# Reordering one scan stage: outputs ahead of taps and inputs, double-buffered staging, rotation tables formed earlier and read back

## What was changed

TensorE's order in the loop becomes `transposed(i + 2)`, `outputs(i)`, `taps(i + 2)`, `inputs(i + 2)`. The staged matrix `bst` gets two buffers and is staged one step earlier. The rotation tables are no longer formed on GpSimd in the scan: VectorE forms them in the first MLP (two at each of two down tiles of the first half, four more between the up tiles of the second half), GpSimd's queue writes them to a DRAM tensor, and the scan's SyncE queue reads them back. VectorE's order in the scan stays.

```diff
 # first MLP, GpSimd
+                if j == 0 and S is not None:
+                    for i in range(KT):
+                        eng.wait_ge(turn_ready, 2 * i + 2)
+                        for k in range(2):
+                            eng.dma_start(S.turns[i, k], (turn_pairs[i % 2])[k]).then_inc(turn_out[i % 2], 16)
 # first MLP, VectorE
+            def turn_table(i):
+                if i == 0:
+                    dve.wait_ge(functions_done, 5)
+                if i >= 2:
+                    dve.wait_ge(turn_out[i % 2], 32 * (i // 2))
+                ca = ...
+                cb = ...
+                for k, op in enumerate((ALU.subtract, ALU.add)):
+                    st.do(V.tensor_tensor(r[k], ca[k], cb[0], ALU.mult))
+                    st.then(V.tensor_tensor(q, ca[1 - k], cb[1], ALU.mult))
+                    V.tensor_tensor(r[k], r[k], q, op).then_inc(turn_ready, 1)
+                    dve.wait_ge(turn_ready, 2 * i + k + 1)
...
+                elif h == 0 and k > 5:
+                    turn_table(2 * k - 12)
+                    turn_table(2 * k - 11)
...
                         hidden_tile(1, i)
+                        if S is not None and i in (1, 5, 9, 13):
+                            turn_table(4 + i // 4)
 # scan
-        bst = ph.sb("bst", [P, 2, 4 * SL, 32])
+        bst = ph.sb("bst", [P, 2, 2, 4 * SL, 32])
...
+            def turns(i):
+                sp.dma_start(rot[:, i % 3]..., S.turns[i]...).then_inc(turn_in[i % 3], 16)
...
+                if i < 3:
+                    turns(i)
...
+                if i + 3 < KT:
+                    sp.wait_ge(rotated, i + 1)
+                    turns(i + 3)
 # scan, GpSimd
-            for i in range(KT):
...
-                    st.do(G.tensor_tensor(r[k], ca[k], cb[0], ALU.mult))
-                    st.then(G.tensor_tensor(q, ca[1 - k], cb[1], ALU.mult))
-                    G.tensor_tensor(r[k], r[k], q, op).then_inc(rot_done, 1)
 # scan, TensorE
                 if i + 2 < KT:
                     transposed(i + 2)
+                outputs(i)
+                if i + 2 < KT:
+                    taps(i + 2)
                     inputs(i + 2)
-                    taps(i + 2)
-                outputs(i)
 # scan, ScalarE
+            stage_b(0)
             for i in range(2):
-                stage_b(i)
                 store_b(i)
+                stage_b(i + 1)
                 stage_c(i)
                 store_taps(i)
             for i in range(KT):
                 if i + 2 < KT:
-                    stage_b(i + 2)
                     store_b(i + 2)
                     stage_c(i + 2)
-                    store_taps(i + 2)
+                if i + 3 < KT:
+                    stage_b(i + 3)
                 if i:
                     gelu(i - 1)
+                if i + 2 < KT:
+                    store_taps(i + 2)
 # scan, VectorE, turn(i)
-                dve.wait_ge(rot_done, 2 * i + 2)
+                dve.wait_ge(turn_in[i % 3], 16 * (i // 3 + 1))
```

More of the change, by code:

```diff
@@ L1868, in ffn @@
         if S is not None:
-            prm_in, angles_ready, functions_done = ph.sems("prm_in", "angles_ready", "functions_done")
+            prm_in, angles_ready, functions_done, turn_ready = ph.sems("prm_in", "angles_ready", "functions_done", "turn_ready")
+            turn_out = ph.sems("turn_out0", "turn_out1")
             bc = K.h[:, 0:4, :].rearrange("p a (q c) -> p a q c", c=16)
@@ L1873, in ffn @@
             prm = K.h[:, 7, 12 * NST:15 * NST].rearrange("p (m q) -> p m q", q=NST)
+            turn_pairs = ((K.h[:, 4, :], K.h[:, 5, :]), (total[:], rest[:]))
             dt, mg, th, th4, sin_t, cos_t, den, rden, cre, cim, ta, tb = [small_w[:, i, :] for i in range(12)]
@@ L2059, in _ @@
                                         ALU.add).then_inc(x_new, 1)
+                if j == 0 and S is not None:
[3 more added lines that the diff above has]
+                            eng.dma_start(S.turns[i, k], (turn_pairs[i % 2])[k]).then_inc(turn_out[i % 2], 16)
+                    for s in turn_out:
+                        eng.wait_ge(s, 16 * KT)
             if not last_ln:
@@ L2329, in wide @@
                 return x.unsqueeze(2).to_broadcast([P, NST, 16])
+            def turn_table(i):
[3 more added lines that the diff above has]
+                    dve.wait_ge(turn_out[i % 2], 32 * (i // 2))
+                ca = [S.ca[:, k, i * 4:i * 4 + 4, :].unsqueeze(3).to_broadcast([P, 4, LA, LB]) for k in range(2)]
+                cb = [S.cb[:, k, i * 4:i * 4 + 4, :].unsqueeze(2).to_broadcast([P, 4, LA, LB]) for k in range(2)]
+                r = [x.rearrange("p (q a b) -> p q a b", a=LA, b=LB) for x in turn_pairs[i % 2]]
+                q = K.h[:, 6, :].rearrange("p (q a b) -> p q a b", a=LA, b=LB)
+                for k, op in enumerate((ALU.subtract, ALU.add)):
[3 more added lines that the diff above has]
+                    dve.wait_ge(turn_ready, 2 * i + k + 1)
             def table_step(h, k):
@@ L2926, in ssm_table_memory @@
     S.steps = table("s_steps", [P, LB])
+    S.turns = nc.dram_tensor("ssm_turns", (KT, 2, P, T), F32, kind="Internal").ap()
     return S
@@ L2945, in ssm_scan @@
         rot = ph.sb("rot", [P, 3, 2, 4, SC])
-        tmp = ph.sb("tmp", [P, 4, SC])
         m = ph.sb("m", [P, 2, 2, T])
@@ L2954, in ssm_scan @@
         y_ps = ph.banks("y_ps", 2)
[L2955 to L2958, removed]
+        (zeroed, b_staged, c_staged, bt_done, bt_stored, w_done, w_read, rotated, y_done, yb_done, g_done, v) = ph.sems(
+            "zeroed", "b_staged", "c_staged", "bt_done", "bt_stored", "w_done", "w_read", "rotated_back", "y_done",
+            "yb_done", "gelu_done", "v")
+        k_done, k_stored, c_zeroed = ph.sems("k_done", "k_stored", "c_zeroed")
+        turn_in = ph.sems("turn_in0", "turn_in1", "turn_in2")
         k_out = ph.sems("k_out0", "k_out1", "k_out2")
@@ L2968, in channels @@
                 return x[t:t + 32, k:k + 4, s * SC:(s + 1) * SC]
+            def turns(i):
+                sp.dma_start(rot[:, i % 3].rearrange("p k q c -> p k (q c)"), S.turns[i].rearrange("k p t -> p k t")).then_inc(turn_in[i % 3], 16)
             for i in range(KT):
@@ L2994, in _ @@
         def _(eng):
-            st = Steps(eng, gp)
             G = nc.gpsimd
@@ L2998, in _ @@
             G.memset(kt[:], 0.0).then_inc(zeroed, 1)
-            for i in range(KT):
[L3000 to L3009, removed]
-                    st.do(G.tensor_tensor(r[k], ca[k], cb[0], ALU.mult))
-                    st.then(G.tensor_tensor(q, ca[1 - k], cb[1], ALU.mult))
-                    G.tensor_tensor(r[k], r[k], q, op).then_inc(rot_done, 1)
-                    eng.wait_ge(rot_done, 2 * i + k + 1)
         @block.tensor
@@ L3024, in transposed @@
                         last = nc.tensor.transpose(b_ps[:, k * T + t * P:k * T + (t + 1) * P],
-                                                   bst[:, k, t * SL:(t + 1) * SL, :].rearrange("p s c -> p (s c)"), K.ident[:])
+                                                   bst[:, i % 2, k, t * SL:(t + 1) * SL, :].rearrange("p s c -> p (s c)"), K.ident[:])
                 last.then_inc(bt_done, 1)
@@ L3042, in taps @@
                 pe.wait_ge(c_staged, i + 1)
+                pe.wait_ge(bt_stored, i + 1)
                 for t in range(4):
                     for k in range(2):
-                        last = nc.tensor.matmul(b_ps[0:32, t * P:(t + 1) * P], bst[:, k, t * SL + SL - 1, :],
+                        last = nc.tensor.matmul(b_ps[0:32, t * P:(t + 1) * P], bst[:, i % 2, k, t * SL + SL - 1, :],
                                                 ct[:, i % 3, 2 * k, t, 0:SL, :].rearrange("p s c -> p (s c)"), start=k == 0, stop=k == 1)
@@ L3083, in stage_b @@
                     act.wait_ge(zeroed, 2)
-                else:
-                    act.wait_ge(k_done, i)
+                elif i >= 2:
+                    act.wait_ge(k_done, i - 1)
                 for r, c in halves:
-                    last = A(bst[r, :, :, c], S.bp[r, :, i * 4:(i + 1) * 4].rearrange("p k q s c -> p k (q s) c"), ACT.Copy)
+                    last = A(bst[r, i % 2, :, :, c], S.bp[r, :, i * 4:(i + 1) * 4].rearrange("p k q s c -> p k (q s) c"), ACT.Copy)
                 last.then_inc(b_staged, 1)
@@ L3161, in scan @@
                                                    ALU.mult, ALU.add))
-                st.sync(scanned)
+                st.sync()
             def finish(i):
```

## The program it belongs to

```python
def s5_mixer(h, w_in, log_dt, a_re, a_im, b_re, b_im, c_re, c_im, d_skip, w_glu, b_glu, w_out):
    u = h @ w_in
    u32 = u.astype(jnp.float32).reshape(B, L, N_GROUPS, GROUP_CH)
    ...
    bu_re = jnp.einsum('blgc,gpc->blgp', u32, bb_re)
    bu_im = jnp.einsum('blgc,gpc->blgp', u32, bb_im)
    ...
    _, _, xr, xi = lax.associative_scan(combine, (a_re_t, a_im_t, bu_re, bu_im), axis=1)
    y = (jnp.einsum('blgp,gcp->blgc', xr, c_re) - jnp.einsum('blgp,gcp->blgc', xi, c_im))
    y = y + d_skip.reshape(N_GROUPS, GROUP_CH) * u32
    g = jax.nn.gelu(y)
    z = g * jax.nn.sigmoid(g @ w_glu + b_glu)
    return z @ w_out

def sq_relu_mlp(h, w1, b1, w2, b2):
    a = jax.nn.relu(h @ w1 + b1)
    return (a * a) @ w2 + b2
```

## The kernel as it stood

| what | value |
|---|---|
| median of the timed runs | 3993.82 us |
| the profiled execution's own time | 3989.32 us |
| its span in the trace | 3987.7 us |
| TensorE matmul busy | 3771.6 us (95%) |
| VectorE busy | 2262.7 us (57%) |
| ScalarE busy | 1629.2 us (41%) |
| GpSimd busy | 1111.7 us (28%) |
| mean granted TensorE clock | 0.975 |
| the scan, from its first operation to its last GELU | 3378.42 to 3497.13 us |

### Profiler output for the unedited kernel

How to read it: one execution, slowest core, us unless ns; L and a number is a source line. 1 busy time by engine, 2 the same in 40 slices (tenths; PEclk the granted TensorE clock), 3 DMA queues, 4 the chain that set the end, 5 groups by cost and what they waited for, 6 DMA issues and landing times. The chain is left out here.

```text
span 3987.7 us, 47199 instructions
## 1 busy us (share of the span) xinstructions
PE 3771.6 (95%) x18274; PEld 3130.7 (79%) x18274; DVE 2262.7 (57%) x3582; ACT 1629.2 (41%) x2212; POOL 1111.7 (28%) x648
## 2 busy tenths in 40 slices
PE   7999989989799999999999999998999998789998
PEld 7888767768688888888878888886778887677886
DVE  3555534443455667655457777776655565855353
ACT  2555554444322234544434444445543223434222
POOL 1222122135244443333334444442030003502002
PEclk9999989989899999999999999999999999999999
DMA  4111021046134344455588888882023322132331
GB/s 150 58 54 52 18 60 48 22 163 206 65 119 129 127 135 158 136 202 201 196 255 264 266 267 264 268 265 87 17 80 107 101 90 69 36 95 74 100 96 64
DMA packets 226122, 514.83 MB, mean 129 GB/s; under 512 B 23760, under 2 KB 98768, under 8 KB 223728
## 3 DMA queue, kind: packets, MB, share of 16 engines
q1 hardware_dynamic: 202640, 406.79, 32.3%
q0 software_dynamic: 18720, 68.17, 5.3%
q10 hardware_dynamic: 4544, 36.89, 2.3%
HBM read 437.59 MB, written 69.21 MB: 127 GB/s over the span
## 5 line engine op out<-in xcount | busy, mean ns | idle before, releaser
L1286 PE MATMUL peer_banks<-peer_h_parts,peer_w_parts 128*128 128x512 f32 x3456 | 801.7, 392 | 14.6 <-POOL peer_w_parts L1479 14.6
L1286 PEld LDWEIGHTS peer_banks<-peer_h_parts,peer_w_parts 128*128 128x128 f32 x3456 | 646.9, 188 | 148.2 <-POOL peer_w_parts L1479 15.5
L1286 PE MATMUL peer_banks<-peer_act_parts,peer_w_parts 128*128 128x512 f32 x3072 | 699.0, 390 | 9.4 <-DVE peer_act_parts L1775 9.4
L1286 PEld LDWEIGHTS peer_banks<-peer_act_parts,peer_w_parts 128*128 128x128 f32 x3072 | 578.5, 188 | 129.9 <-issue 9.8
L1479 POOL TENSOR_TENSOR peer_w_parts<-slots,peer_w_parts 128x1024 fp32r<-128x1024 f32 x144 | 344.4, 2392 | 572.2 <-ACT peer_w_parts L1607 572.2
L1286 PE MATMUL ffn_ps<-h_parts,ffn_w_parts 128*128 128x512 f32 x1920 | 450.1, 396 | 19.8 <-DVE h_parts L2382 11.0
L1607 ACT ACTIVATE peer_w_parts<-slots 128x1024 fp32r<-128x1024 f32 x272 | 286.9, 1055 | 391.9 <-PE peer_banks L1286 390.6
L1286 PEld LDWEIGHTS ffn_ps<-h_parts,ffn_w_parts 128*128 128x128 f32 x1920 | 364.9, 190 | 103.6 <-DVE ffn_w_parts L2226 15.7
L1286 PE MATMUL ffn_ps<-ffn_hidden,ffn_w_parts 128*128 128x512 f32 x1920 | 439.7, 391 | 2.3 <-DVE ffn_hidden L2289 2.3
L1286 PEld LDWEIGHTS ffn_ps<-ffn_hidden,ffn_w_parts 128*128 128x128 f32 x1920 | 361.5, 188 | 79.1 <-issue 3.9
L175 POOL TENSOR_TENSOR peer_slab<-peer_slab 128x1024 f32<-128x1024 f32 x96 | 236.8, 2466 | 336.2 <-ACT peer_slab L182 335.8
(11 more groups left out here) (539 smaller groups left out, 5432.5 us busy)
## 6 DMA issues: line engine op xcount, KB each, us to landing
slots<-in_peer_u SPq DMA_DIRECT2D x128, 512.0 KB, 3.6
slots<-in_peer_v SPq DMA_DIRECT2D x128, 512.0 KB, 4.9
slots<-in_mlp_w SPq DMA_DIRECT2D x128, 512.0 KB, 3.5
peer_slab<-in_w_mod POOLq DMA_DIRECT2D x96, 512.0 KB, 4.3
peer_acts<-h SPq DMA_DIRECT2D x128, 256.0 KB, 2.4
peer_gates<-peer_slab ACTq DMA_DIRECT2D x16, 2048.0 KB, 15.6
peer_slab<-peer_acts SPq DMA_DIRECT2D x128, 256.0 KB, 5.2
peer_slab<-peer_gates SPq DMA_DIRECT2D x128, 256.0 KB, 5.6
```

What stands on the lines that cost most here:

```text
L1286: last = nc.tensor.matmul(out, w(a, k), x(b, k), start=start and k == ks[0] and n == 0, stop=stop and k == ks[-1] and n == 2)
```

## On the chip

Slower: a run takes 0.63% more time than it did.

The change makes the kernel slower: 4018.87 us (median of 4 runs, 4016.26 to 4020.31) against 3993.80 us, a ratio of 1.0063 with a 95% interval of 1.0049 to 1.0076. That is 25.1 us; the two profiled executions lie 28.4 us apart (spans 4016.1 and 3987.7 us), since the one before is 4.5 us under its median.

What follows compares the result with a forecast made beforehand. TensorE was taken as busy almost throughout, with VectorE setting the scan's pace; 10 us for the chain, 13 for the clock and 0 to 2 for the tables (summing to 4017 to 4019 us) stood behind 4015 us, range 4001 to 4023.

Steps and rivals of the forecast that it cites:

- the chain: Scan: outputs, taps, inputs, turn, finish, turn-back run in sequence, 14.0 us a step; six steps take 84 us, 10 more.
- the clock: Scan: if TensorE's clock falls in every step's idle stretch, each costs 1.7 to 2.7 us more, six 13 us.
- the tables: MLP: rotation tables, 6 operations each, formed on VectorE, which has half its time free; priced at 0 to 2 us.
- The start: Start of the scan: changes by about 1 us either way.
- The way to the other side: Scan: outputs hide the inputs, VectorE's 10.2 us sets the step, six steps save 13 us, kernel 3981 us; faster 0.07.

## Looking back

### Why the prediction was right in direction and range, and what it mis-sized

The kernel became 25.1 us slower (3993.80 to 4018.87 us). The prediction said 4015 us, within 4001 to 4023, and slower with a chance of 0.83. Its terms add up to somewhat more than it named: 3993.8, 10 for the chain, 13 for the clock and 0 to 2 for the tables make 4017 to 4019 us.

**The main cause, as predicted: TensorE's new order closes a chain through TensorE and VectorE.** The inputs of step i+2 now stand behind the outputs of step i on TensorE. On VectorE the turn (the product of the inputs' result and the rotation table) needs the inputs, the turn-back of a step must be done before its outputs, and VectorE does the turn ahead of the next turn-back. In the trace after, from the second turn-back on, the outputs start 0.06 us after a turn-back ends and the turn 0.09 to 0.10 us after the inputs end, so nothing in the chain overlaps. With the old order put back and all else of the change kept, the kernel took 3989.28 us; with the new order alone put into the kernel before, 4016.62 us (before beside these runs: 3993.18 us). The order is enough for the loss, and without it there is none.

**The chain's length: predicted 14.0 us a step, measured 14.16 us** from turn-back to turn-back, in a run whose pauses on TensorE were filled with sixteen extra matmuls a step, at a granted clock of 1.00. Against 12.17 us before that is 2.0 us a step.

**The clock: the mechanism was right, its price too low.** The prediction put it at 1.7 to 2.7 us a step, 2.2 in the middle. Toward the end of each pause of 4.71 us TensorE's clock fell to half (0.50, 1.2 of 2.4 GHz), and the step was 16.91 us with the pauses and 14.16 us with them filled: 2.75 us a step. The fillers' results are used by nobody, and they took the changed kernel from 4018.87 to 4003.97 us. So of 23.7 us in five steps of the scan, the chain makes 10 us and the clock 13.7 us. The Trainium skill ("TensorE: Matmul & The Clock Gate", section "HAM oscillation — how this bites in real kernels") describes a pattern of this kind: short bursts of matmuls with a longer wait behind each, so that the engine is throttled anew in every wait and every burst begins slowly. The trace agrees on the slow start in every step: the outputs took 7.14 us behind the pause and 4.44 us in the run with the pauses filled. It differs in the lengths: here the burst, some 12 us, was longer than the pause of 4.71 us, and the clock fell all the same.

**The start: mis-sized.** The prediction let the start of the scan change by 1 us either way and priced all six steps alike. The first turn-back did come earlier (3400.78 - 3378.50 = 22.28 us after the MLP's last copy, 25.16 us before), but the second one came 3.3 us later: that step took 20.64 us, not 16.9. Two rows of the timeline after lie on it; the row below them is before's:

```profile
3403.93 3.80 SPq L3015 DMA_DIRECT2D scan_kt<-scan_kt  x6
...
3407.10 0.79 PE L3081 MATMUL scan_y_ps<-scan_u,scan_kt 128*128 128x128 f32 x2 [1.40 <-DMA scan_kt<-scan_kt]
```

```profile
3400.66 13.00 SPq L2979 DMA_DIRECT2D scan_kt<-scan_kt  x9
```

The first turn-back ended at 3403.13, but the first outputs started only at 3407.10, 3.97 us later. TensorE stood idle for 0.63 us of this, then did the next transposes at half clock (3403.76 to 3405.70), then waited 1.40 us for a copy of the taps matrix. From 3407.10 to the taps at 3414.11 the outputs took 7.01 us, about as long as in the five steps behind it (6.95 to 7.31 us), so it is the late start that makes the extra 3.7 us. SyncE's queue issued the copy 25.43 us after the MLP's last copy, where before it was 23.43 us; the loads of three tables, 0.6 us each, now stand ahead of it in that queue. What the kernel would gain with the copy ahead of the loads wasn't measured.

**The close number owes something to luck.** From the end of the first turn-back to the end of the seventh, six steps took 105.18 us after and 74.45 us before, 30.7 us more, where the prediction had 10 for the chain and 13 for the clock. As an estimate from the figures above, the chain makes 10.5 of it (six steps of 14.16 us less 74.45), the clock 16.5 (six times 2.75) and the late start 3.7. The stretch ahead of it, from the MLP's last copy to the end of the first turn-back, made up for a part: 24.63 us after, 28.41 us before, 3.8 us less, which lies outside the 1 us either way.

**The tables in the MLP: rightly priced at almost nothing.** In the stretch of the MLP with the 48 added operations VectorE was busy for 183 of 327 us before and for 214 of 327 us after, and TensorE's second products there took 326.1 us, 325.8 us before. What they may have cost lies in the start of the scan, where their loads stand ahead of the copy.

**The way to the other side was too hopeful.** The prediction named 3981 us for the case that VectorE's 10.2 us set the step. With the chain opened by the old order, and all else of the change kept, the step was 11.36 us and the kernel took 3989.28 us: TensorE, which never waited for VectorE there, and ScalarE set it, 1.81 us of each step being waits for two of ScalarE's copies. What the change took off VectorE was real, a turn-back of 2.35 us where GpSimd's work beside it had made up to 3.31 us. The Trainium skill ("GPSIMD Engine Reference", section "Key points") says that GpSimd shares its SBUF interfaces with VectorE and contends with instructions that have two SBUF inputs. The traces agree: in the kernel before, the add of two SBUF halves took 1.75 us beside an operation of GpSimd (the row below; GpSimd's ran from 3404.64 to 3406.76) and 0.68 us without one, and the turn, which reads PSUM on one side, took 2.35 us in both cases.

```profile
3405.57 1.75 DVE L3153 TENSOR_TENSOR scan_bu<-scan_m 128x512 f32<-128x512 f32 x1
```

### What to carry to other kernels

Before you move a block in one engine's queue, follow one round through all engines and add up what must now run one after the other; a software pipeline keeps its depth only if each engine starts the far-ahead work before the work that waits. The pauses made this way cost time twice here, once for the chain and once for the slower clock behind each pause, and the second was the larger part (13.7 against 10 us in five steps). Taking work off the busiest engine pays only down to the next chain: read the waits of the second-busiest engine first.

### What the runs showed that was not expected

- The length of a single pause didn't tell whether the clock falls. With the inputs put ahead of the taps in the changed kernel (4002.20 us), idle stretches of 0.77 and 1.89 us around 1.3 us of matmuls were enough (0.61 and 0.53 in the stretches behind them). And two pauses of the same 3.26 us ended differently. In the kernel before, the clock was 1.00 at the end of the pause ahead of the last outputs (the first pair of rows); in the change with the old order put back it was 0.50 at the end of the pause ahead of the last but one (the second pair). The first eight matmuls behind it took 1.16 and 2.08 us. What decides between the two no run here shows.

```profile
3488.00:3490.00 2.00, 0.00 (x0) 0.00 (x0) 2.00 (x4) 0.63 (x1) 0.00 (x0) 1.00 0.00 0
```

```profile
3490.80 1.16 PE L3061 MATMUL scan_y_ps<-scan_pq,scan_ct 128*128 128x127 f32 x8 [3.26 <-DVE scan_pq L3183]
```

```profile
3478.00:3480.00 2.00, 1.05 (x5) 1.05 (x6) 2.00 (x3) 0.00 (x0) 0.00 (x0) 0.50 0.30 78
```

```profile
3478.95 2.08 PE L3085 MATMUL scan_y_ps<-scan_pq,scan_ct 128*128 128x127 f32 x8 [3.26 <-DVE scan_pq L3210]
```

- The trace of the changed kernel put 49.1 us of VectorE's idle time ahead of the turns down to "issue", that is, to nothing it could see, although the turns start within 0.1 us of the inputs' end. In the kernel before with the new order alone the same wait (7.29 us in one step) is put down to the inputs' matmuls.
- All of the change but its order on TensorE (VectorE relieved of GpSimd's company, two buffers, tables read back) moved the kernel by 0.1%: 3989.28 against 3993.18 us, ratio 0.999 (0.998 to 1.000), where 3976 to 3986 us had been expected.
